# A projection stage that begins on half of its modulation columns

## What was changed

The four slabs are loaded in the order shift 0, scale 0, shift 1, scale 1 (a half is four of the eight feature chunks), and each lies in its own stretch of the memory of h, so that h of the first half can be written after two slabs. The columns are made in two halves. Units 0 to 3 run side by side in the four PSUM banks, feature chunk by feature chunk; slabs 2 and 3 are multiplied between them. Units 4 to 7 run in four blocks of two feature chunks, two units at a time, with the turns of groups 1 and 2 and one turn of keys in each block. From unit 8 on the order is as before, except that the key turns of units 4 to 8 come after units 8, 9 and 10. Two more slots hold x tiles 8 and 9, so only tiles 0 and 1 wait for a slot. ScalarE now writes both the high part of h and the exact h, and VectorE only subtracts. The scratch output of the squares moves to another buffer, and two small semaphores are merged into another.

```diff
-    XSLOT = {t: s for s, t in enumerate((2, 3, 4, 5, 6, 7))}
-    XSLOT.update({8: 0, 9: 1, 0: 2, 1: 3})
+    XSLOT = {t: s for s, t in enumerate((2, 3, 4, 5, 6, 7, 8, 9))}
+    XSLOT.update({0: 0, 1: 1})
...
-    def h_turns_in(n, k):
-        if n == 0:
-            return [(0, k + 2)] if k + 2 < KD else []
-        if n in (2, 3) and k % 2 == 1:
-            return [(1, (n - 2) * 4 + k // 2)]
-        if 4 <= n < 8 and k in (2, 5):
-            return [(2, (n - 4) * 2 + k // 4)]
-        return []
-
-    turns = [("h", 0, 0), ("h", 0, 1)]
-    for n in range(NU + LAG):
-        if n < NU:
-            for k in range(KD):
-                turns += [("h", g, j) for g, j in h_turns_in(n, k)]
-        if n - LAG in turned:
-            turns.append(("qk", n - LAG))
+    SLAB_OF = (0, 2, 1, 3)
+    SLAB_AT = (0, 2, 1, 3)
+    TOGETHER = 4
+    BLOCKS = 4
+    STEADY = 2 * TOGETHER
+
+    def turned_after(n):
+        late = {STEADY: (4, 5), STEADY + 1: (6,), STEADY + 2: (7, 8)}
+        return [m for m in late.get(n, (n - LAG,)) if m in turned]
+
+    turns = [("h", 0, k) for k in range(KD)] + [("h", 1, 0), ("h", 1, 1)]
+    for e in range(BLOCKS):
+        turns += [("h", 1, j) for j in (2 * e + 2, 2 * e + 3) if j < KD]
+        turns += [("h", 2, j) for j in (2 * e, 2 * e + 1)]
+        turns.append(("qk", e))
+    for n in range(STEADY, NU + LAG):
+        turns += [("qk", m) for m in turned_after(n)]
     turn_no = {what: i for i, what in enumerate(turns)}
+    h_turns = [i for i, what in enumerate(turns) if what[0] == "h"]
...
-            wm = b.sb(early, "w_mod_first", [P, EARLY, KD, MC])
+            wm = b.sb(early, "w_mod_first", [P, EARLY, KD // 2 * KEYS])
...
+        xw = b.at("x_in_last", [P, 2, D], F32, zone)
...
+            if XSLOT[t] >= 6:
+                return xw[:, XSLOT[t] - 6]
             return xs[:, XSLOT[t] * D:(XSLOT[t] + 1) * D]
 
         def x_round(t):
-            return 2 if t in (8, 9, 0, 1) else 1
+            return 2 if t in (0, 1) else 1
+
+        def slab(j):
+            return wm[:, SLAB_AT[j], 0:KD * MC].rearrange("p (k n) -> p k n", k=KD)
...
-            for j in range(EARLY):
-                if j == EARLY - 1:
-                    for k in range(RAW):
-                        load_w(0, k)
-                sp.dma_start(wm[:, j], wmod[:, :, j * MC:(j + 1) * MC]).then_inc(s_slab[j], 16)
-                if j < EARLY - 1:
-                    load_x(XORDER[j])
-            for i in range(EARLY - 1, 6):
-                load_x(XORDER[i])
+            def load_slab(j):
+                sp.dma_start(slab(j), wmod[:, :, SLAB_OF[j] * MC:(SLAB_OF[j] + 1) * MC]).then_inc(s_slab[j], 16)
+
+            load_slab(0)
+            load_x(XORDER[0])
+            load_slab(1)
+            for t in XORDER[1:TOGETHER]:
+                load_x(t)
+            for k in range(RAW):
+                load_w(0, k)
+            load_slab(2)
+            load_slab(3)
             for k in range(RAW, KD):
                 load_w(0, k)
-            for t in XORDER[6:]:
+            for t in XORDER[TOGETHER:]:
                 load_x(t)
             for k in range(RAW):
                 load_w(1, k)
...
-                if i == 0:
-                    act.wait_ge(s_cols, 1)
+                if g == 0 and k % (KD // 2) == 0:
+                    act.wait_ge(s_cols, 2 * k // KD + 1)
                 act.wait_ge(s_T, i + 1)
                 act.activation(hH[:, k, at:at + w], psT[:, i % 2, 0:w], ACT.Identity, bias=mcol[:, who, 0, k:k + 1],
+                               scale=mcol[:, who, 1, k:k + 1])
+                if i >= 1:
+                    act.wait_ge(s_Tl, max(j for j in h_turns if j < i) + 1)
+                act.activation(ht[:, 0:w], psT[:, i % 2, 0:w], ACT.Identity, bias=mcol[:, who, 0, k:k + 1],
                                scale=mcol[:, who, 1, k:k + 1]).then_inc(s_Th, 1)
...
-            for i in range(4):
+            for i in range(TOGETHER):
                 square(i)
             for k in range(RAW):
                 w_high(0, k)
-            h_high(0, 0)
-            h_high(0, 1)
-            square(4)
-            square(5)
-            for n in range(NU + LAG):
+                h_high(0, k)
+            for k in range(RAW, KD):
+                w_high(0, k)
+            for k in range(RAW, KD):
+                h_high(0, k)
+                if k > RAW:
+                    square(k - 1)
+            square(KD - 1)
+            out_chunk(0)
+            out_chunk(1)
+            h_high(1, 0)
+            h_high(1, 1)
+            for e in range(BLOCKS):
+                for j in (2 * e + 2, 2 * e + 3):
+                    if e == 0:
+                        out_chunk(j)
+                    if j < KD:
+                        h_high(1, j)
+                if e == 0:
+                    square(KD)
+                    square(KD + 1)
+                for j in (2 * e, 2 * e + 1):
+                    h_high(2, j)
+                turned_high(e)
+            for k in range(PRE):
+                w_high(1, k)
+            load_part(0)
+            load_part(1)
...
-                dve.wait_ge(s_T, i + 1)
+                w = len(tiles) * P
                 dve.wait_ge(s_Th, i + 1)
-                if i >= 1:
-                    dve.wait_ge(s_Tl, i)
-                step(nc.vector.tensor_scalar(ht[:, 0:w], psT[:, i % 2, 0:w], mcol[:, who, 1, k:k + 1], mcol[:, who, 0, k:k + 1],
-                                             ALU.mult, ALU.add))
                 nc.vector.tensor_tensor(hL[:, k, at:at + w], ht[:, 0:w], hH[:, k, at:at + w].bitcast(F32), ALU.subtract).then_inc(s_Tl, 1)
...
+            def columns(half):
+                ks = slice(half * KD // 2, (half + 1) * KD // 2)
+                dve.wait_ge(s_mt, 2 * half + 2)
+                for v in range(2):
+                    last = nc.vector.tensor_tensor(mcol[:, :, v, ks], C[:, v, ks].rearrange("p k c -> p c k"),
+                                                   bcol[:, v, ks].unsqueeze(1).broadcast_to([P, 2, KD // 2]), ALU.add)
+                step(last)
+                nc.vector.scalar_tensor_tensor(mcol[:, :, 1, ks], mcol[:, :, 1, ks], 1.0,
+                                               gcol[:, ks].unsqueeze(1).broadcast_to([P, 2, KD // 2]), ALU.add, ALU.mult).then_inc(s_cols, 1)
+
+            mod_part(0)
+            x_norm(0)
+            mod_part(1)
+            x_norm(1)
+            columns(0)
+            x_norm(2)
+            x_norm(3)
             for k in range(RAW):
                 w_low(0, k)
-            h_low(0, 0)
-            h_low(0, 1)
+                h_low(0, k)
+            mod_part(2)
+            mod_part(3)
+            w_low(0, RAW)
+            w_low(0, RAW + 1)
+            columns(1)
+            h_low(0, RAW)
+            w_low(0, RAW + 2)
+            h_low(0, RAW + 1)
+            w_low(0, RAW + 3)
             x_norm(4)
+            h_low(0, RAW + 2)
             x_norm(5)
-            for n in range(NU + LAG):
+            h_low(0, RAW + 3)
+            x_norm(6)
+            x_norm(7)
+            h_low(1, 0)
+            h_low(1, 1)
+            for e in range(BLOCKS):
+                if e == 0:
+                    rotary(0)
+                    h_low(1, 2)
+                    rotary(1)
+                    h_low(1, 3)
+                    x_norm(8)
+                    x_norm(9)
+                elif e < 3:
+                    rotary(e + 1)
+                    h_low(1, 2 * e + 2)
+                    h_low(1, 2 * e + 3)
+                for j in (2 * e, 2 * e + 1):
+                    h_low(2, j)
+                turned_low(e)
+            for k in range(PRE):
+                w_low(1, k)
+            rotary(4)
+            rotary(5)
...
+            def products(n, k):
+                c, t = units[n]
+                w, m, tok = CH[c][1], c * KD + k, slice(t * P, (t + 1) * P)
+                if k == 0 and n >= 4:
+                    pe.wait_ge(s_che, n - 3)
+                if n == first_of[c]:
+                    pe.wait_ge(s_wl, m + 1)
+                if c == 0:
+                    pe.wait_ge(s_Tl, turn_no["h", group_of(t), k] + 1)
+                for i, (H, W) in enumerate(((hH, wH), (hL, wH), (hH, wL))):
+                    last = nc.tensor.matmul(psC[:, n % 4, 0:w], H[:, k, tok], W[:, m % WR, 0:w],
+                                            start=(k + i == 0), stop=(k == KD - 1 and i == 2))
+                if n == last_of[c] and k < KD - 1:
+                    last.then_inc(s_wf, 1)
+                if k == KD - 1:
+                    last.then_inc(s_ch, 1)
+
+            pe.wait_ge(s_silu, 1)
+            mod_slab(0)
+            mod_columns(0)
+            mod_slab(1)
+            mod_columns(1)
             t_h(0, 0)
             t_h(0, 1)
-            for n in range(NU + LAG):
+            for k in range(KD):
+                for n in range(TOGETHER):
+                    products(n, k)
+                if k + 2 < KD:
+                    t_h(0, k + 2)
```

(123 more changed lines are left out.)

## The computation

```python
mod = jax.nn.silu(c) @ w_mod[l] + b_mod[l]            # (1, 6*1024)
mod_c = jax.nn.silu(c_ctx) @ w_mod[l] + b_mod[l]
sh1, sc1, gt1, sh2, sc2, gt2 = jnp.split(mod[:, None, :], N_MOD, axis=-1)
csh1, csc1, cgt1, csh2, csc2, cgt2 = jnp.split(mod_c, N_MOD)
h = modulate(rmsnorm(x, g_pre_mix[l]), sh1, sc1)      # h * (1 + scale) + shift
hc = modulate(rmsnorm(ctx, g_pre_mix[l]), csh1, csc1)
dq, dk, dv, gq, gk, gv = project(h, w_in[l], q_norm_g[l], k_norm_g[l])   # h @ w_in, 1024 x 2304
...
```

## Where the time went without the edit

| | |
|---|---|
| median of three runs | 1997.85 us (1990.44 to 1999.27) |
| span of the profiled execution | 1993.3 us |
| PE (matmul) busy, whole span | 1849.7 us, 93% |
| DVE busy | 1273.7 us, 64% |
| ACT busy | 1109.9 us, 56% |
| PE busy 50 to 60 us, granted clock | 7.93 us, 0.80 |
| PE busy 60 to 70 us, granted clock | 7.41 us, 0.83 |
| PE busy 80 to 90 us; DVE busy | 8.30 us; 9.38 us |
| PE busy 100 to 120 us | 20.00 us |

### Profiler output for the unedited kernel

The page is one execution under the profiler, slowest core; times in us unless marked ns, Lnnn a source line. Parts: engine busy times, 40 slices in busy tenths (PEclk is TensorE's granted clock), DMA queues, the critical chain, the costliest instruction groups (busy, mean ns, idle before and its releaser), DMA issues.

```text
span 1993.3 us, 42261 instructions
## 1 busy us (share of the span) xinstructions
PE 1849.7 (93%) x12486; PEld 1018.4 (51%) x12487; DVE 1273.7 (64%) x2155; ACT 1109.9 (56%) x1520; POOL 740.3 (37%) x1115
## 2 busy tenths in 40 slices
PE   4899989798999999898988999999999999999995
PEld 1687767565666656576643343333343334344432
DVE  2854275455888855476444676776767677776666
ACT  2422121465666656532323677777777777777772
POOL 1101021221011111025443566656656665656652
PEclk8999999799999999999989999999999999999998
DMA  8365345435344232169535889799999899899975
GB/s 289 111 179 184 126 127 150 113 93 121 87 116 106 53 87 41 49 212 155 113 89 166 308 288 345 222 351 332 355 355 352 272 347 359 279 346 340 296 237 213
DMA packets 154071, 416.80 MB, mean 209 GB/s; under 512 B 22177, under 2 KB 77345, under 8 KB 129105
## 3 DMA queue, kind: packets, MB, share of 16 engines
q1 hardware_dynamic: 94466, 302.87, 43.3%
q0 software_dynamic: 49808, 95.89, 20.3%
q10 hardware_dynamic: 9712, 16.99, 2.7%
HBM read 351.50 MB, written 83.67 MB: 218 GB/s over the span
## 4 chain that ended last, share of the span: by engine, by line
DMA 25%; PE 20%; issue 5%; POOL 3%; DVE 3%; POOLq 1%; ACT 1%; DVEq 0%; SPq 0%; ACTq 0%
DMA y_scratch<-e_y,e_target_index 22%; PE ps_rg L2193 7%; PE ps_d L2209 3%; PE ps_y L2102 2%; PE ps_rg L2121 2%; PE ps_d L2140 1%; DMA gathered<-h_scratch,e_gather_index 1%; POOL e_weight L1568 1%; PE ps_d L2102 1%; PE ps_y L2177 1%; DMA x_in<-in_tokens 1%; PE ps_rg L2196 1%; DMA e_token<-slot_scratch,e_slot_row 1%; POOL gathered L1581 1%; PE ps_rg L2112 0%
## 5 line engine op out<-in xcount | busy, mean ns | idle before, releaser
L2193 PE MATMUL ps_rg<-weight_slabs,gatheredT 128*32 128x512 f32 x3456 | 509.5, 594 | 2.3 <-ACT weight_slabs L1703 1.0
L2196 PE MATMUL ps_rg<-w_experts_gate_up,gatheredT 128*32 (+1 forms) x1152 | 508.3, 594 | 0.0
L1963 DVE COPY weight_slabs<-w_experts_gate_up 128x1024 f32 x576 | 372.2, 707 | 43.2 <-PE ps_rg L2193 40.3
L1703 ACT ACTIVATE weight_slabs<-w_experts_gate_up 128x1024 f32 x288 | 304.5, 1058 | 69.9 <-PE ps_rg L2193 50.3
L1971 DVE COPY weight_slabs<-w_experts_down 128x1024 f32 x288 | 194.0, 716 | 152.1 <-PE ps_rg L2193 147.1
L2193 PEld LDWEIGHTS ps_rg<-weight_slabs,gatheredT 128*32 128x32 f32 x3456 | 139.7, 110 | 281.8 <-issue 254.9
L990 DVE TENSOR_REDUCE neg_max<-ps_scores 128x1 f32<-128x1280 f32 x128 | 190.1, 1489 | 133.2 <-PE ps_scores L1091 133.0
L2209 PE MATMUL ps_d<-weight_slabs,e_actT 128*32 128x512 f32 x1728 | 260.2, 592 | 2.2 <-ACT weight_slabs L1709 2.2
L2213 PE MATMUL ps_d<-w_experts_down,e_actT 128*32 x576 | 258.9, 592 | 0.0
L1596 POOL DMA_INDIRECT y_scratch<-e_y,e_target_index x72 | 133.4, 1853 | 134.8 <-DMA y_scratch<-e_y,e_target_index 99.4
L1709 ACT ACTIVATE weight_slabs<-w_experts_down 128x1024 f32 x144 | 152.3, 1058 | 54.7 <-PE ps_rg L2193 49.3
(11 more groups left out here) (327 smaller groups left out, 3101.8 us busy)
## 6 DMA issues: line engine op xcount, KB each, us to landing
w_experts_gate_up<-in_w_exp_gate SPq DMA_DIRECT2D x64, 1024.0 KB, 6.4
w_experts_gate_up<-in_w_exp_up SPq DMA_DIRECT2D x64, 1024.0 KB, 9.6
w_experts_down<-in_w_exp_down SPq DMA_DIRECT2D x64, 1024.0 KB, 10.6
w_mod_later<-in_w_mod ACTq DMA_DIRECT2D x32, 512.0 KB, 4.6
w_mod_first<-in_w_mod SPq DMA_DIRECT2D x4, 2048.0 KB, 16.0
w_in_raw<-in_w_in SPq DMA_DIRECT2D x32, 256.0 KB, 3.9
y_scratch<-in_k_zeros SPq DMA_DIRECT2D x16, 512.0 KB
values<-in_tokens SPq DMA_DIRECT2D x10, 512.0 KB, 11.9
```

The lines of the kernel that those rows point to most:

```text
L1703: act.activation(slab[:, (v + j) % SLABS, 0].rearrange("p (a m) -> p a m", a=2), gate_up_part(ring_gu, gate_up_slot(w), j), ACT.Copy).then ...
L1963: last = nc.vector.tensor_copy(slab[:, (v + j) % SLABS, q - 1].rearrange("p (a m) -> p a m", a=2), gate_up_part(ring_gu, gate_up_slot(w), j))
L2193: last = nc.tensor.matmul(psR[tile(q)], xT[m][:, k, tile(q)], W, start=(k == 0), stop=(k == KD - 1))
L2196: last = nc.tensor.matmul(psR[tile(0)], xT[m][:, k, tile(0)], gate_up_chunk(ring_gu, slot, k), start=(k == 0), stop=(k == KD - 1))
```

## On the chip

Slower: a run takes 1.2% more time than it did.

The changed kernel takes 2020.22 us (median of four runs, 2016.43 to 2027.17) against 1996.71 us of the kernel before on the same chip: a ratio of 1.0121, 95% interval [1.0095, 1.0147], so about 24 us slower. The forecast was 2001 us, "within 0.5%" as the likeliest case, with 1984 to 2013 as its range; the time lies outside it.

What follows compares the result with a forecast made beforehand. TensorE was taken to bound the stage, fed by ScalarE and VectorE. Savings of 26 us against costs of 31 left some 5 us against the change, taken as 3 because waits were worst-case: 2001 us, range 1984 to 2013.

Steps and rivals of the forecast that it cites:

- within 0.5%: Whole kernel: outcome class given chance 0.55, against faster 0.18 and slower 0.27.
- The first projection starts near 34 us, 14 us earlier: Start of projections: the fourth x tile comes about 25.5 us, so the first matmul near 34 instead of 48.18, 14 us saved.
- Unit 0 gives back 9 us, and waits before transposes 3 us: First units: unit 0 took 17.5 us for some 8 us of work, 9 us back; waits before transposes give 3 us.
- Slabs and columns 6 us: Projection stream: slabs 2 and 3, 1.90 us each, and their columns now stand between projections, costing 6 us.
- Wait for the second half of the columns: Before chunk 4: columns ready only after chunk 3, then two ScalarE passes and a subtraction; 3.5 us of wait.
- Start of the second group: Second group of tiles: it waits for its squares and norms, costing 3.5 us.
- Turns of tiles 0 and 1 waiting for squares and norms: First block: turns wait for two 1.06 us squares standing behind h(1,3), rstd and norm; 6 us.
- Three turns in a row through two banks: Every block: the longer split, 2.3 us, is waited for; about 3.6 us in the middle blocks, 10 in all.
- The low clock behind the long waits: TensorE: each long wait can also lower the granted clock, costing 2 us.
- The backlog of rotaries behind the blocks: 256-wide units: VectorE's backlog of rotaries stalls them; part of the strongest way to the slower side, 2013 us.
- the case for the slow side: Granted clock falls at each of four long waits and rotaries stall the 256-wide units: 2013 us; slower has chance 0.27.
- The bottleneck: Projection stage: TensorE bounds it; once all columns are there ScalarE and VectorE feed it, later it is nearly always busy.

## Looking back

### Why the prediction was wrong

The main cause first. Units 4 to 7, taken in four blocks of two feature chunks, hold TensorE up in its program order: 21.7 us of waits in 61 us, and behind most of these waits the matmuls run at 1.2 GHz for a while. The prediction gave this low clock 2 us; it took about 10. Before, the same units took 25.7 us with no wait. With these units run one after another again, their turns, ScalarE's copies of the finished units and VectorE's rotaries (their rotary embedding) in step with them, and all else as changed, the kernel took 1991.78 us against 1993.76 before (ratio 0.9995); with the blocks kept but their turns spread and the first block's copies, rotaries and squares moved ahead, 1995.41 us (1.0010). Either way the 24 us are gone.

Point by point:

- *The first projection starts near 34 us, 14 us earlier.* Right: 32.37 us, 15.8 us earlier. Little of it is left in the end: with all columns made first, attention began only 5.1 us later still in the one trace, and the times (2021.71 us, ratio 1.0128) cannot be told from those of the change. The slabs in the stream (twice 1.90 us and twice 0.95 for the columns) and the wait of 2.83 us ahead of chunk 4 use up most of the rest.
- *Unit 0 gives back 9 us, and waits before transposes 3 us.* Too high by some 4 us. Units 0 to 3 took 42.4 us before (48.18 to 90.60) and 39.1 us after (32.37 to 71.44), with 5.7 us of slabs and columns and 2.8 us of wait new in them, and eight turns of tiles and two of keys, about 3.7 us, moved out. So some 8 us came back of the 12; the waits of this stretch before, 6.9 us, are most of it.
- *The side costs named.* Slabs and columns 6 us: 5.7. Wait for the second half of the columns 3.5 us: 2.83. Start of the second group 3.5 us: 0.32 + 1.92. Turns of tiles 0 and 1 waiting for squares and norms 6 us: 5.80. These four were read rightly, or a little high, from durations and program order.
- *Three turns in a row through two banks: 10 us in all.* As idle time too high, 1.14 + 2.66 + 2.66 + 1.35 = 7.8 us; as a cost too low. With the turns spread and nothing else changed, the kernel took 2002.36 us (ratio 1.0047). In its trace the stretch from the first turn of tiles 6 to 9 to the first 256-wide matmul took 60.0 us instead of 76.0: 9.1 us less idle time, 2.6 of them in the two long waits of the first block, and 6.8 us less busy time, which is the clock.
- *The low clock behind the long waits: 2 us.* This is the term of the sum that was mis-sized most, and the step that failed. From the first projection to the first 256-wide matmul 53 pairs of neighbouring 512-wide matmuls stand 0.43 us apart after the change, 8 before; 45 times 0.20 us are 9 us, without the turns that slowed down with them. The prediction let only "long" waits cost clock. In the timeline of TensorE after, low clock also follows waits of 2.04 and 0.62 us with two turns behind them:

```profile
109.33 0.44 PE L728 MATMUL ps_turn<-ident,values 128*128 128x128 f32 x2 [2.04 <-DVE hT_low L561]
110.39 1.11 PE L737 MATMUL ps_turn<-ident,rope_a 128*128 128x128 f32 x4 [0.62 <-DVE hT_low L561]
111.16 0.77 PE L766 MATMUL ps_chunk<-w_in_high,hT_high 128*128 128x512 f32 x1
111.73 0.63 PE L766 MATMUL ps_chunk<-w_in_high,hT_low 128*128 128x512 f32 x1
...
113.01 0.47 PE L766 MATMUL ps_chunk<-w_in_high,hT_low 128*128 128x512 f32 x1
113.32 0.39 PE L766 MATMUL ps_chunk<-w_in_low,hT_high 128*128 128x512 f32 x1
113.55 0.40 PE L766 MATMUL ps_chunk<-w_in_high,hT_high 128*128 128x512 f32 x1
```

  The matmuls start 0.43 us apart up to 113.01, then 0.31 and 0.23 us: this block began at 1.2 GHz, and so did the one before it. The Trainium skill, page "TensorE: Matmul & The Clock Gate", section "HAM oscillation — how this bites in real kernels", describes a loop in which a wait for DMA between short bursts of matmuls sends the clock down in each round. By that section, the trace agrees, here with waits for VectorE in place of DMA: the blocks with 2.66 us of wait had a granted clock of 0.77 and 0.88, the same blocks with 0.50 us, the turns spread, had 1.00.
- *Waits that were not in the sum.* TensorE waits 4.40 us for a PSUM bank in the first block (and 1.78 us for one ahead of unit 8). Units 6 and 7 need the banks of units 2 and 3, which ran side by side with 0 and 1 and ended with them. ScalarE's copies of them out of the banks wait for rotaries 0 and 1, as the copies go through a buffer for two units. Timeline of VectorE, ScalarE and TensorE after:

```profile
77.26 0.69 DVE L609 TENSOR_TENSOR rope_a<-rope_a,rope_b 128x512 f32<-128x512 f32 x1
78.05 0.60 ACT L444 ACTIVATE qk_rows<-ps_chunk 128x512 f32<-128x512 f32 x1 [2.96 <-DVE rope_a L609]
...
79.20 0.48 PE L766 MATMUL ps_chunk<-w_in_high,hT_high 128*128 128x512 f32 x1
...
80.97 0.69 DVE L561 TENSOR_TENSOR hT_low<-h_exact,hT_high 128x512 fp32r<-128x512 f32 x1 [3.01 <-ACT h_exact L417]
...
83.10 0.69 DVE L609 TENSOR_TENSOR rope_a<-rope_a,rope_b 128x512 f32<-128x512 f32 x1
83.89 0.60 ACT L444 ACTIVATE qk_rows<-ps_chunk 128x512 f32<-128x512 f32 x1 [2.96 <-DVE rope_a L609]
84.54 0.79 PE L766 MATMUL ps_chunk<-w_in_high,hT_high 128*128 128x512 f32 x1 [4.40 <-ACT qk_rows L444]
...
90.87 1.05 ACT L393 ACTIVATE turned_high<-values 128x1024 f32<-128x1024 f32 x1
```

  The copy of unit 2 (78.05) is in time for unit 6, which starts at 79.20. The wait is that of unit 7: the copy of unit 3 (83.89) needs rotary 1, whose last instruction starts at 83.10, and rotary 1 stands behind a split that must first be turned. The same rows show the squares' place: the square of tile 0 (90.87) stands behind the split of a turn that TensorE could start only after the bank wait. With the squares, copies and rotaries put ahead and nothing else changed, the square of tile 0 ran at 79.97 us, so its data was there. The Trainium skill, page "PSUM — Partial Sum Buffer", section "Engine vs sequencer instructions", calls the queues of ScalarE and VectorE strictly first in, first out. By that rule, the trace agrees: the square ran 10.9 us earlier, though only the order of instructions had been altered. In that run the wait of 4.40 us did not appear, the first 256-wide matmul came 7.2 us earlier, and the kernel took 2007.99 us (1.0059).
- *The backlog of rotaries behind the blocks.* It was put only into the case for the slow side, not into the sum. From the first 256-wide matmul to the first reduce of attention the kernel before takes 228.5 us and the changed one 235.4; the six kernels of the experiments lie between 233.9 and 235.7. Of the 6.9 us between the two, 3.7 are idle time (21.3 against 17.6) and 3.2 busy time. The idle time differs in the first 70 us of this stretch, where TensorE's timeline of after shows:

```profile
152.13 0.39 PE L766 MATMUL ps_chunk<-w_in_high,hT_high 128*128 128x256 f32 x1 [2.32 <-DVE w_in_low L554]
154.12 1.09 PE L737 MATMUL ps_turn<-ident,rope_a 128*128 128x128 f32 x4 [0.57 <-DVE rope_a L599]
175.28 0.30 PE L737 MATMUL ps_turn<-ident,rope_a 128*128 128x128 f32 x1 [0.68 <-DVE rope_a L609]
178.32 1.89 PE L825 MATMUL ps_mod<-w_mod_later,c_silu 128*2 128x512 f32 x8 [2.74 <-DMA w_mod_later<-in_w_mod]
```

  and that of before:

```profile
144.81 1.04 PE L714 MATMUL ps_mod<-w_mod_later,c_silu 128*2 128x512 f32 x8 [0.37 <-issue]
153.75 1.04 PE L714 MATMUL ps_mod<-w_mod_later,c_silu 128*2 128x512 f32 x8 [1.73 <-DMA w_mod_later<-in_w_mod]
174.88 0.50 PE L689 MATMUL ps_chunk<-w_in_high,hT_high 128*128 128x512 f32 x1 [0.66 <-DVE w_in_low L518]
```

  The waits shown are 6.3 and 2.8 us; low clock follows soon behind each of the two longer ones. Only two of the four waits after are for rotaries (0.57 and 0.68 us); the longer ones are for a weight split and a DMA. These 5 to 7 us come with something that all six kernels share with the changed one, such as the handover at units 8 to 10. What makes them was not separated, and the cause of this part stays open.
- *The bottleneck.* That ScalarE and VectorE feed TensorE in this stage was right in words, but the chain of a split is as long whichever of the two makes the exact h: with VectorE making it again the kernel took 2017.25 us (1.0124). Taking work off VectorE, 0.81 us a split, moved nothing.

The sum as it came out, to the first 256-wide matmul (18.1 us later): 15.8 us earlier start; against it 18.0 us more idle time (24.9 against 6.9) and 15.9 us more busy time (90.2 against 74.2), of which 5.7 are slabs and columns and some 10 low clock, 9 of them in the pairs counted above. 7 us more follow up to attention.

### What to carry to other kernels

A start that is 16 us earlier is worth only what the next stage does not wait for: walk the program order of every engine past the moved work, and list for each bank and buffer who must have emptied it. Keep turns that pass through two banks apart by as much matmul work as one split takes (here a split of 2.2 us, with two turns on the way and six matmuls, 1.4 us, between turns, left 0.5 us of wait a block). Price a recurring wait of TensorE from what its work costs behind it in the rows, at the clock granted there, and not from the idle time alone.

### What the runs showed that was not expected

Clock follows even short waits: 2.66 us of wait in a block of 12 us brought a mean granted clock of 0.77 and 0.88 in two successive blocks, so that removing 2.2 us of idle time in each saved 4.8 us in the first and 3.6 us in the second.

Moving a wait can make another: with the copy of unit 0 ahead of the squares of tiles 8 and 9 on ScalarE, and rotary 0 ahead of the norm of tile 9 on VectorE, the first turn of tiles 6 to 9 waited 4.26 us instead of 0.32. Still the first 256-wide matmul came 7.2 us earlier, with the turns left three in a row.
